# The samples' rows of two output layers: from eight columns of the array at a time to four 32-column strips at once

**Profile.** The page is one execution under the profiler, slowest core; times in us unless marked ns, Lnnn a source line. Parts: engine busy times, 40 slices in busy tenths (PEclk is TensorE's granted clock), DMA queues, the critical chain, the costliest instruction groups (busy, mean ns, idle before and its releaser), DMA issues.

```text
span 1680.2 us, 24310 instructions
## 1 busy us (share of the span) xinstructions
PE 1620.6 (96%) x9081; PEld 1208.5 (72%) x9081; DVE 1077.0 (64%) x1959; ACT 649.6 (39%) x1248; POOL 446.5 (27%) x336
## 2 busy tenths in 40 slices
PE   6999999999999999998999999999999999999998
PEld 4788888888888886443677777777777777774542
DVE  6578696968787776223536676867767676766311
ACT  3324243423333342112146554555555454555100
POOL 5021223222122200011133342433253434323100
PEclk9999999999999999999999999999999999999999
DMA  9581919273645643423032544444453635456230
GB/s 268 146 231 60 263 39 266 64 227 108 183 143 148 211 130 115 117 83 117 18 104 85 164 139 145 150 126 145 151 165 129 197 127 181 153 188 232 95 131 27
DMA packets 254086, 242.35 MB, mean 144 GB/s; under 512 B 23162, under 2 KB 219962, under 8 KB 253970
## 3 DMA queue, kind: packets, MB, share of 16 engines
q1 hardware_dynamic: 242834, 204.21, 39.9%
q0 software_dynamic: 11136, 36.59, 6.3%
HBM read 212.63 MB, written 95.24 MB: 183 GB/s over the span
## 4 chain that ended last, share of the span: by engine, by line
PE 84%; DVE 10%; issue 3%; ACT 2%; DMA 1%; SPq 0%; POOL 0%; DVEq 0%; ACTq 0%; POOLq 0%
PE psum L1906 41%; PE psum L1930 8%; PE psum L2386 6%; PE psum L1983 6%; PE psum L2202 4%; PE psum L2179 4%; PE psum L2186 3%; PE psum L1894 2%; PE psum L2235 2%; PE psum L2141 1%; DVE arena L1248 1%; PE psum L2023 1%; PE psum L2044 1%; PE psum L1995 1%; PE psum L2037 1%
## 5 line engine op out<-in xcount | busy, mean ns | idle before, releaser
L1906 PE MATMUL psum<-arena 128*128 128x252 f32 (+1 forms) x3472 | 828.1, 389 | 6.4 <-DVE arena L1258 4.7
L1906 PEld LDWEIGHTS psum<-arena 128*128 128x128 f32 x3472 | 649.1, 193 | 132.4 <-issue 30.6
L1258 DVE TENSOR_TENSOR arena<-arena,psum 128x252 f32<-128x252 f32 (+1 forms) x310 | 130.5, 421 | 228.8 <-PE psum L1906 217.1
L813 POOL TENSOR_TENSOR arena<-arena 128x1024 f32<-128x1024 f32 x64 | 155.3, 2427 | 224.2 <-DMA arena<-k_pages 204.5
L1085 ACT ACTIVATE arena<-psum,arena 128x256 f32<-128x256 f32 (+7 forms) x128 | 93.8, 739 | 135.2 <-DVE arena L1596 134.8
L889 ACT COPY arena<-psum 128x252 f32<-128x252 f32 (+1 forms) x124 | 46.1, 371 | 240.1 <-PE psum L1906 239.9
L2386 PE MATMUL psum<-arena 128*128 128x512 f32 (+1 forms) x288 | 128.1, 596 | 0.2 <-DMA arena<-in_w_o_b 0.2
L1930 PE MATMUL psum<-arena 128*128 128x512 f32 (+1 forms) x288 | 128.1, 600 | 0.1
L676 POOL TENSOR_TENSOR arena<-arena 128x512 f32<-128x512 f32 x31 | 41.0, 1322 | 294.8 <-issue 144.9
L1983 PEld LDWEIGHTS psum<-arena 128*128 128x128 f32 x896 | 108.1, 192 | 4.4 <-issue 1.0
L1983 PE MATMUL psum<-arena 128*128 128x64 f32 x896 | 106.1, 271 | 0.0
(11 more groups left out here) (247 smaller groups left out, 2157.5 us busy)
## 6 DMA issues: line engine op xcount, KB each, us to landing
k_pages<-in_cache_k SPq DMA_DIRECT2D x64, 512.0 KB, 6.5
v_pages<-in_cache_v SPq DMA_DIRECT2D x64, 512.0 KB, 7.2
arena<-k_pages SPq DMA_DIRECT2D x64, 512.0 KB, 3.5
arena<-v_pages SPq DMA_DIRECT2D x64, 512.0 KB, 5.6
arena<-in_w_in_a SPq DMA_DIRECT2D x32, 512.0 KB, 7.0
arena<-in_x_prompt SPq DMA_DIRECT2D x16, 512.0 KB, 6.3
arena<-in_w_kv SPq DMA_DIRECT2D x16, 512.0 KB, 5.6
arena<-in_w_in_b SPq DMA_DIRECT2D x16, 512.0 KB, 7.5
```

The costliest lines, as they stand in the source:

```text
L813: pool.tensor_tensor(k_ring[:, m % 2], k_ring[:, m % 2], q_all[:, m % S:m % S + 1, :].broadcast_to([P, PAGES, P]), ALU.mult).then_inc(kq_m ...
L1258: dve.tensor_tensor(out, more, bank[n % 2][:, 0:size(u)], ALU.add).then_inc(of.by_dve, 1)
L1906: ins = pe.matmul(bank[n % 2][:, 0:size(u)], w[:, k, :], x[:, k, :], start=(k == 0 and r in (0, 1, 3, 4)), stop=(k == HK - 1), skip_group_ ...
```

**Old kernel.**

| what | us |
|---|---|
| median of three runs | 1670.71 |
| lowest and highest of them | 1663.86, 1670.80 |
| the profiled execution, whole | 1681.86 |
| its span, first to last instruction | 1680.2 |
| TensorE busy | 1620.6 (96 % of the span) |
| weight loads on TensorE | 1208.5 (72 %) |
| VectorE busy | 1077.0 (64 %) |
| ScalarE busy | 649.6 (39 %) |
| POOL busy | 446.5 (27 %) |
| mean granted TensorE clock | 0.987 of full speed |

**Computes.**

```python
# layer A, hgrn_layer
o = rms_norm(o, g_norm).reshape(bsz, t, A_WIDTH).astype(x.dtype) * jax.nn.silu(gate)
return x + o @ w_o, s_t.astype(s0.dtype)
# layer B, fox_layer
o = forgetting_attention(q, k_all, v_all, c_all)
o = o.reshape(bsz, t, B_WIDTH).astype(x.dtype) * jax.nn.silu(gate)
return x + o @ w_o
```

**Modification.** The last eight columns of a head's 32-column slice `[:, N - 32:N]` are the samples'; the 24 before them are prompt rows, and are computed along. Head `h` is multiplied into the PSUM strip at partition 32·(h mod 4): four heads write four strips of one bank, the other four heads add to them. A bank then holds four partial sums, each with the samples in its last eight rows. ScalarE copies the bank to SBUF, and one product with `smp_rows` (128x8: row 32s + 24 + i has a one in column i) picks and adds the four partial sums. `smp_rows` is three small additions of VectorE at the program's start.

```diff
+            dve.wait_ge(ident_set, 1)
+            ends = [ident[:, b + 32 - S:b + 32] for b in range(0, P, 32)]
+            me.chain(dve.tensor_tensor(smp_rows, ends[0], ends[1], ALU.add))
+            me.chain(dve.tensor_tensor(smp_rows, smp_rows, ends[2], ALU.add))
+            dve.tensor_tensor(smp_rows, smp_rows, ends[3], ALU.add).then_inc(smp_rows_set, 1)
...
+            def strip_out(n, src, dst):
+                act.wait_ge(strip_done, n + 1)
+                act.copy(dst, src).then_inc(strip_taken, 1)
...
+                if t == 0:
+                    for j in range(2):
+                        strip_out(j, bank[6 + j], strip_rows[:, 512 * j:512 * j + 512])
...
+            for j in range(2):
+                strip_out(2 + j, bank[4 + j], weights[:, 0, 512 * j:512 * j + 512])
...
+            def strips(heads, w, j, dst):
+                for h in range(AH):
+                    b = 32 * (h % 4)
+                    ins = pe.matmul(dst[b:b + 32], heads[h][:, N - 32:N], w[h][:, 512 * j:512 * j + 512],
+                                    start=(h < 4), stop=(h >= 4), skip_group_check=True)
+                ins.then_inc(strip_done, 1)
+            def strip_sum(n, src, dst):
+                pe.wait_ge(strip_taken, n + 1)
+                return pe.matmul(dst[0:S], smp_rows, src, start=True, stop=True, skip_group_check=True)
...
             y_tile(1)
+            for j in range(2):
+                strips(o_heads, [w_o[:, h] for h in range(AH)], j, bank[6 + j])
             y_tile(2)
             turn(0)
-            for t in range(3, TT + 1):
+            pe.wait_ge(strip_taken, 2)
+            for t in range(3, TT):
                 y_tile(t)
                 turn(t - 2)
+            pe.wait_ge(smp_rows_set, 1)
+            for j in range(2):
+                pe.wait_ge(tile_v.sem, tile_v.at(f"new{j}", TT - 2))
+                strip_sum(j, strip_rows[:, 512 * j:512 * j + 512], bank[j]).then_inc(y_done, 1)
+            turn(TT - 2)
             turn(TT - 1)
...
-            for n in range(12, 2 * (TT + 1)):
+            y_part(12, 0, AH)
+            pe.wait_ge(pt_a, TT * PAIRS)
+            pe.wait_ge(pt_v, TT * PAIRS)
+            pe.wait_ge(smp_gate, PAIRS)
+            pe.wait_ge(fin_done, 4 * PAIRS)
+            for j in range(2):
+                strips(o_y, w_ob, j, bank[4 + j])
+            for n in range(13, 2 * TT):
                 y_part(n, 0, AH)
+            for j in range(2):
+                n = 2 * TT + j
+                pe.wait_ge(yb_v, n - 2)
+                strip_sum(2 + j, weights[:, 0, 512 * j:512 * j + 512], bank[(0, 1, 7)[n % 3]]).then_inc(yb_done, 1)
```

More of the change, by code:

```diff
@@ L205, in build @@
         ones_mean = area(P)
+        smp_rows = area(S)
         spare_at = used[0]
@@ L255, in build @@
         assert used[0] <= temps + 9 * 1024
+        strip_rows = arena[:, temps + 7 * N:temps + 7 * N + D]
         y_room = o_t[:, 0:EARLY, :].rearrange("p h n -> p (h n)")
@@ L392, in build @@
         kq_mult, top_set, sq_done = sem("kq_mult"), sem("top_set"), sem("sq_done")
-        sq_set = sem("sq_set")
+        sq_set, smp_rows_set = sem("sq_set"), sem("smp_rows_set")
+        strip_done, strip_taken = sem("strip_done"), sem("strip_taken")
         w_ob_loaded, resb_loaded, y_stored = sem("w_ob_loaded"), [sem("resb_loaded0"), sem("resb_loaded1")], [sem("y_stored0"), sem("y_stored1")]
@@ L2359, in y_part @@
                 t, j = divmod(n, 2)
-                rows = P if t < TT else S
                 dst = bank[(0, 1, 7)[n % 3]]
@@ L2376, in y_part @@
                         pe.wait_ge(w_ob_loaded, 32)
-                        if t == TT:
-                            pe.wait_ge(smp_gate, PAIRS - 1)
                         pe.wait_ge(fin_done, 4 * (PAIRS - 1))
@@ L2382, in y_part @@
                         pe.wait_ge(gate_half, PAIRS)
[L2383 to L2386, removed]
+                        pe.wait_ge(fin_done, 4 * (PAIRS - 1) + t // 2 + 1)
+                    ins = pe.matmul(dst, o_y[h][:, cols(t)], w_ob[h][:, 512 * j:512 * j + 512],
                                     start=(h == 0), stop=(h == AH - 1), skip_group_check=True)
```

**Predicted.** The prediction took TensorE, at work 84 % of the span, as the bound. Layer A's 3.58 - 6.48 = -2.9 us and layer B's -6.35 sum to -9.25, from 1670.71 to 1661.5 us, range 1655 to 1667.

**Outcome.** Faster: a run takes 0.5% less time than it did.

The changed kernel takes 1661.32 us, the median of 20 runs (1656.66 to 1668.95), where the kernel before takes 1670.43 us in 20 runs (1663.86 to 1675.49). The ratio is 0.995, with a 95 % interval of 0.9939 to 0.9962: 6.3 to 10.2 us faster. The forecast was 1661.5 us.

A forecast was written before the change was run, and what follows sets the result against it.

The forecast's parts named there:

- The strips, 3.58 us a layer: Both layers: 32 records in four strips run four at once, 3.43 us plus 0.15, where samples took 13.73 us.
- the forecast's slower rival: Both layers: strips run one after another, 13.73 us for 3.43 each; +11.4 us, 1682.1 us; chance 4 %.
- The selecting product, 1.72 us: Each layer: two matmuls, four records of the samples' form at 0.429 us, 1.72 us.
- Front of layer A, +3.58: Strips between tiles 1 and 2, in matmuls without a gap, move everything behind them by 3.58 us.
- The turn of tile 7, -6.48: Layer A's end: the turn waits for VectorE's list and comes 6.48 us earlier, not 12.
- The rival in which VectorE is not in the way: Layer A: tile 7's turn follows tile 6's as before, another 4.2 us earlier; -13.5, 1657.2 us; chance 5 %.
- Behind that turn, 0 (bounds -0.4 to +2.9): Layer A: forget gates' product as cold as before, 0; all groups cold +2.9, all warm -0.4 us.
- the lower bound: Layer A, forget gates' product all warm: VectorE's sums end at 802.55, the product at 802.95, so only -0.4 us.
- Layer B's wait, 2.08: Behind half 12 TensorE stands still 2.08 us until VectorE raises `smp_gate`, with halves 13 to 15 queued behind.
- Layer B's strips at full clock: Layer B: strips take 3.58 us, within -13.73 + 2.08 + 3.58 + 1.72 = -6.35 us.
- The sum: Whole kernel: layer A -2.90 and layer B -6.35 give -9.25 us, a run of 1661.5 us.
- The chances: Whole kernel: 0.50 for faster by over 0.5 %, 0.45 for within 0.5 %, 0.05 for slower.

The follow-up runs named there:

- the strips one half later: Changed kernel with layer B's strips behind half 13 instead of half 12: 1656.95 us, 0.9918 of before; with another chip 1657.9 us, 0.9931.
- one-strip kernel: Changed kernel with all eight heads added into the strip at partition 0 instead of four strips: 1679.94 us, 1.0068 times before.
- the reordered list: Changed kernel with VectorE's layer A additions of tile 7 and the samples moved ahead of weights and input sums: 1660.98 us, 0.9942 of before.
- before, once more: The kernel before, unchanged, profiled again in one execution: 1669.21 us.
- layer B alone: Changed kernel with layer A's samples taken as before, so only layer B is changed: 1660.78 us, 0.9951 of before.
- the second execution: The changed kernel, unchanged, run and profiled again: 1660.9 us, 0.9951 of before.
- the gap kernel with the reordered list: Changed kernel with layer A's strips behind tile 5's turn, layer B's behind half 13, and VectorE's layer A list reordered: 1653.04 us, 0.9903 of before.

**Why the prediction was right, and where its terms were off.**

- *The strips, 3.58 us a layer*: 3.57 and 3.64 at full clock. The bound from the decoding's four strips held for records four times as long; the serial strips (the forecast's slower rival) happen only when one strip is used, and then cost what that rival said (13.85 us; the runs +10.7 us against its +11.4). The factor from the rows is 13.85/3.57 = 3.9. The Trainium skill gives less (page "TensorE: Matmul & The Clock Gate", section "Measured speedup vs the span model"), 3.07 for four row strips and 2.38 for three column strips; the measurement decides.
- *The selecting product, 1.72 us*: 1.89 as busy time in layer A, in a gap that hides it, and 1.89 in layer B, uncovered at the end, as forecast.
- *Front of layer A, +3.58*: +3.76, the strips' 3.57 and 0.19 more. The 0.2 us lie in the full-width records directly behind the strips, which the sum took at their usual time: with the strips one half later, the two halves ahead of them take 13.74 us and the two behind 13.95. In the one-strip kernel it is the same (three halves behind the strips in 20.81 us, as after the change, where three of before take 20.6), so the overlap is not the reason; the cause stays open.
- *The turn of tile 7, -6.48*: -6.50, from 18.85 to 12.35 us between the chain's turns of tiles 5 and 7. Right by its reason too: the reordered list moved the turn, so VectorE's list held it. The rival in which VectorE is not in the way falls.
- *Behind that turn, 0 (bounds -0.4 to +2.9)*: -0.6 between these two executions, and the reason given, the forget gates' product as cold as before, did not hold. The turn of tile 7 and the next unit, on TensorE before:

```profile
790.64 1.09 PE L2097 MATMUL psum<-arena 128*128 128x128 f32 x8 [3.12 <-DVE arena L1469]
791.82 1.97 PE L1906 MATMUL psum<-arena 128*128 128x252 f32 x8
```

After the change they ran at half clock, 1.97 and 3.01 us, and the clock was back before the forget gates' product, which took 4.81 us instead of 6.27. Stretches after:

```profile
784.00:785.00 1.00, 1.00 (x4) 0.83 (x3) 0.00 (x0) 0.97 (x3) 1.00 (x2) 0.50 0.02 4
786.00:787.00 1.00, 0.70 (x9) 0.57 (x8) 1.00 (x2) 0.19 (x1) 1.00 (x1) 1.00 0.00 0
```

What ended last then was VectorE's four sums, until 793.10, as in the working of the lower bound; from there to the transposes of the log gates it is 12.2 us, and from the end of the forget gates' product before 12.3.

The longer wait need not be the reason, though. Three executions with layer A's old list took 24.59 us from the turn of tile 7 to the log gates' transposes (before), 26.24 (before, once more) and 23.98 (layer B alone); the last had the same short wait as before, and its clock too fell early (granted 0.50 from 785 to 788 us) and was back at 1.00 before the product:

```profile
789.11 4.82 PE L2420 MATMUL psum<-arena 128*16 128x344 f32 x48 [0.28 <-ACT arena L1006]
```

The changed list took 23.99 and 24.08. So behind the turn the difference is between 0 and -2.2 us, by the execution of before that is taken; the step that failed was to take the half clock of one execution for the kernel's.

- *Layer B's wait, 2.08*: 2.26 to 2.28, because the hand-over from VectorE to TensorE is 0.25 us where 0.05 was assumed.
- *Layer B's strips at full clock*: so in three executions of four. The forecast weighed half clock in layer A alone, and missed it here: +1.70 in such an execution, so -4.21 instead of -5.90 as in the second execution.
- *The sum*: -9.25 forecast, -9.14 and -7.55 by places, -9.1 by the medians. Layer A's end came out 0.6 better than forecast, its front 0.2 and layer B, at full clock, 0.45 worse; they nearly cancel, so the total is better than its terms, by luck. Layer B's 0.45 are 0.2 in the wait, 0.2 in the halves behind the strips and 0.06 in the strips.
- *The chances*: the ratio's interval, 0.38 to 0.61 % faster, straddles the line of 0.5 %, as 0.50 for faster and 0.45 for no change said (the parts named for faster add up to 0.47 or 0.48).
- *A reading*: the chain's 64 records are four prompt halves, as the prediction's next sentence has it, and not the samples' halves too; the sum used the right one.

What stays open: why the clock fell in one of the four executions of the same list in layer B; and how much of the 3 to 4 us that a reordered VectorE list takes from stretch A reaches the end, since the runs do not tell those kernels apart.

**What to carry to other kernels.**

Work with few output columns cost a full record each here, and four column strips divided that by 3.9. Count what the strips bring along: here the copies out fell into ScalarE's idle time, and the summing product lay in a gap in layer A and stood uncovered, with 1.9 us, at the end of layer B. No run shows the change with the copies uncovered. Place the new block by what TensorE waits for, not by where its inputs are first ready: the same 3.57 us were a full loss at the front of a dense row of matmuls, free in a gap that another engine makes, and in layer B cost a 2.3 us wait when put one half too early. And when an engine's work is cut ahead of a wait, look at the other engine's list first: here 6.5 of the 12 us removed came through, and 4.1 us of the rest were VectorE's own order.

**What the runs showed of the hardware that was not expected.**

The granted clock fell 1.3 us into the strips, behind a wait of 2.28 us and a smaller one of 1.25 us some 8 us earlier, in one execution; in three others the same two waits stood at the same places, and it stayed at 1.00. VectorE's sums of inputs (L1495) took 1.2 us each where POOL was idle (two in 2.44 us; four in 4.95 in the gap kernel with the reordered list). Beside POOL's sums four took 6.88 us, two of them 1.2 and two 2.2 us, and one of POOL's own took 3.92 us in place of 1.27. So the two engines slowed each other here, and where such sums stand changes what they cost.
